# Attention on pairs of key tiles over two PSUM banks, and GpSimd's modulation work moved out of the attention stage

### Which function is being tuned?

```python
mod = (c_act @ w_ada[l] + b_ada[l])[:, None, :]            # w_ada: 1024 x 6144
shift1, scale1, gate1, shift2, scale2, gate2 = jnp.split(mod, 6, axis=-1)

h = rms_norm(x, mix_pre_g[l]) * (1.0 + scale1) + shift1
z = h @ w_in[l]                     # 8 query heads, 2 key/value heads of 64, Fourier part, gates
g_a = jax.nn.sigmoid(z[..., o4:o5] + b_gate[l, :D_MODEL])
g_f = jax.nn.sigmoid(z[..., o5:] + b_gate[l, D_MODEL:])
q = apply_rope(rms_norm(q, q_norm_g[l]), cos, sin)
k = apply_rope(rms_norm(k, k_norm_g[l]), cos, sin)
y_attn = block_attention(q, k, v) @ w_attn_branch[l]       # softmax(q k^T / 8) v, all 2048 keys
y_four = fourier_mix(f) @ w_fourier_branch[l]
y = (g_a * y_attn + g_f * y_four) @ w_out[l]
x = x + gate1 * rms_norm(y, mix_post_g[l])

h = rms_norm(x, ffn_pre_g[l]) * (1.0 + scale2) + shift2
u = depthwise_conv_centred(h @ w_up[l], conv_w[l], conv_b[l])
a, bval = jnp.split(u, 2, axis=-1)
y = (jax.nn.gelu(a, approximate=True) * bval) @ w_down[l]
x = x + gate2 * rms_norm(y, ffn_post_g[l])
```

### What was edited?

Attention goes by 64 pairs of key tiles. The scores of a pair lie in two neighbouring PSUM banks, three pairs take six banks; exp, p_hi and p_lo are one instruction for a pair (128x520), with three buffers each. All three value matmuls of a head go into one bank, 6 or 7 by turns, so the low values have zero columns at both sides as the high ones have ones; the second half of them lies where x_own was, which is loaded again later. VectorE makes p_hi of one pair in four.

Of the modulation, row blocks up to 33 (before: 28) are scaled by ScalarE and added by GpSimd in the gate stage, two for each block, through a ring of four buffers; blocks 34 to 39 are done by VectorE after the branches. GpSimd does no low parts of the gate, branch and output weights any more; VectorE does them all. The sums of the fourth part of the modulation stand at the start of attention.

```diff
-N_SCALED = 4 * KD - ADA_SLOTS - 1
+ADA_RING = 4
+N_SCALED = 4 * KD + 2
-S_BANKS, S_AHEAD = 5, 5
+PAIRS = NH * NT // 2
+PB = 3
-PF, PH = 6, 6
...
 def lo_on_pool(n):
-    return (W_Q <= n < W_UP and n % 2 == 1) or (W_UP <= n < W_DN and n % 4 == 3)
+    return (W_Q <= n < W_G and n % 2 == 1) or (W_UP <= n < W_DN and n % 4 == 3)
...
# SyncE, gate stage
         for j in range(2 * KD):
             w_load(W_G + SLOTS + j)
-            if j >= ADA_SLOTS:
-                if j < 2 * ADA_SLOTS:
-                    sp.wait_ge(s_qT, 4 * (j - ADA_SLOTS + 1))
-                ada_load(2 * KD + j - ADA_SLOTS)
-        for n in range(4 * KD - ADA_SLOTS, N_LATE):
+            for i in range(2 * j - 2, 2 * j) if j > 2 else range(ADA_RING) if j == 0 else ():
+                if 2 * KD + i < N_SCALED:
+                    ada_load(2 * KD + i)
+        sp.wait_ge(s_asum, 4)
+        for n in range(N_SCALED, N_SCALED + 3):
             ada_load(n)
         for n in range(W_B + SLOTS, NW):
             w_load(n)
+            if n == W_B + SLOTS:
+                for i in range(N_SCALED + 3, N_LATE):
+                    ada_load(i)
+                sp.dma_start(xo[:], io["x_own"]).then_inc(s_xo, 16)
...
# GpSimd, gate stage and attention
-        for j in range(W_B - W_G):
-            low.upto(W_G + j + AHEAD)
-            if j > ADA_SLOTS:
-                ada(2 * KD + j - ADA_SLOTS - 1)
-        for n in range(N_SCALED, N_LATE):
+        for n in range(2 * KD, N_SCALED):
             ada(n)
...
# ScalarE, attention
+        for g in range(PAIRS):
+            if g % NT == 7 and g > NT:
+                o_high(g // NT - 1)
+            if g in (12, 28, 44):
+                high.upto(W_B + 4 + (12, 28, 44).index(g))
+            act.wait_ge(s_qk, g + 1)
+            if g >= PB:
+                act.wait_ge(s_plo, g - PB + 1)
+            b = 2 * (g % PB)
+            act.activation(p_f[g % PB][:], ps[:, b:b + 2, 0:T], ACT.Exp, scale=HD ** -0.5).then_inc(s_exp, 1)
+            if g == 0:
+                neg_max_store(1, range(2, 3))
+            elif not high_on_dve(g - 1):
+                p_high(g - 1)
...
# VectorE, after the branches
-        low.upto(W_UP)
+        for i in range(N_LATE - N_SCALED):
+            low.upto(W_O + 6 + i)
+            ada_mixed(N_SCALED + i)
...
# TensorE, attention
-            n, first, last = NKV * j + h // 4, j == 0, j == NT - 1
-            two = lambda v, e: v[:, e - h % 2:e - h % 2 + 2, :].rearrange("p e d -> p (e d)")
-            hi, bank = two(v_hi, 1 + 2 * n), ps[:, 5 + h % 2, 0:T]
-            pe.matmul(ps[:, 7, 0:T], two(v_lo, 1 + n), p_hi[:, s % PH, :], start=first, stop=last)
-            pe.matmul(bank, hi, p_hi[:, s % PH, :], start=first, stop=False)
-            pe.matmul(bank, hi, p_lo[:, s % PH, :], start=False, stop=last).then_inc(s_pv, 1)
+            bank = ps[:, 6 + h % 2, 0:T]
+            for t in range(2):
+                n = NKV * (2 * jj + t) + h // 4
+                low, n_low = v_lo[n // NT], n % NT
+                two = lambda v, e: v[:, e - h % 2:e - h % 2 + 2, :].rearrange("p e d -> p (e d)")
+                first, last = jj == 0 and t == 0, jj == NT // 2 - 1 and t == 1
+                pe.matmul(bank, two(low, 1 + 2 * n_low), p_hi[:, g % PB, t], start=first, stop=False)
+                pe.matmul(bank, two(v_hi, 1 + 2 * n), p_hi[:, g % PB, t], start=False, stop=False)
+                m = pe.matmul(bank, two(v_hi, 1 + 2 * n), p_lo[:, g % PB, t], start=False, stop=last)
+            m.then_inc(s_pv, 1)
...
+        scores(0)
+        scores(1)
+        turn_neg_max(1, range(2, 3))
+        pe.wait_ge(s_nmq, 5)
+        ada_sums(3)
+        scores(2)
+        for g in range(PAIRS):
+            if g + PB < PAIRS:
+                scores(g + PB)
+            if g == NT // 2 - 1:
+                pe.wait_ge(s_mod, 4)
+            values(g)
```

More of the change, by code:

```diff
@@ L180, in program @@
     own_sq = at("own_sq", A_H, [P, KD, T])
-    p_hi, p_lo = (at(f"p_{n}", A_H + i * PH * T * 4, [P, PH, T], F32R) for i, n in enumerate(("hi", "lo")))
+    p_hi, p_lo = (at(f"p_{n}", A_H + i * PB * 2 * T * 4, [P, PB, 2, T], F32R) for i, n in enumerate(("hi", "lo")))
     A_A = A_H + 16640
@@ L199, in program @@
     xt_lo = [at(f"xt_lo{i}", o + 4 * KB, [P, KD, P], F32R) for i, o in enumerate(xt_at)]
+    a_st += [at(f"ada_ring{i}", A_X + 16640 + i * 4 * KB, [P, D]) for i in range(ADA_RING)]
+    a_st += [at(f"ada_mixed{i}", o, [P, D]) for i, o in enumerate((A_A, A_A + 4 * KB, A_A + ADA_SLOTS * 4 * KB, 42 * KB, 46 * KB, 50 * KB))]
     q_z = [at(f"q_z{i}", 16 * KB + i * 2 * KB, [P, FW]) for i in range(len(QT))]
@@ L227, in program @@
     s_x = [sem(f"x_pair_loaded{i}") for i in range(len(x_st))]
-    s_ast = [sem(f"ada_loaded{i}") for i in range(ADA_EARLY)]
+    s_ast = [sem(f"ada_loaded{i}") for i in range(N_ONCE + N_LATE - N_SCALED + ADA_SLOTS)]
     s_w = [sem(f"w_loaded{i}") for i in range(SLOTS)]
+    s_vzero = sem("v_lo_zeroed")
     s_wkv, s_out = sem("wkv_loaded"), sem("out_stored")
@@ L447, in ada @@
                 pool.wait_ge(s_ast[u], 16 * filled)
-                if k == 0 and i == 4:
-                    pool.wait_ge(s_asum, 2)
                 dst = st if k else acc
                 pool.tensor_scalar(dst[:], st[:], c_act[:, k:k + 1], 0.0, ALU.mult, ALU.add).then_inc(s_asp, 1)
-                pool.wait_ge(s_asp, n - N_SCALED + 1)
+                pool.wait_ge(s_asp, n - N_LATE + 1)
             if k:
@@ L462, in gpsimd @@
         pool.memset(neg_mx[:, 0:HD], 0.0).then_inc(s_nmset, 1)
-        for e in (0, 2 * NT + 1):
-            pool.memset(v_lo[:, e, :].bitcast(F32), 0.0)
+        pool.memset(v_lo[0][:, 0::2, :].bitcast(F32), 0.0)
         pool.memset(v_hi[:, 0::2, :].bitcast(F32), 1.0).then_inc(s_vset, 1)
@@ L467, in gpsimd @@
             xt_low(t)
+            if t == 3:
+                pool.wait_ge(s_xn, 1)
+                pool.memset(v_lo[1][:, 0::2, :].bitcast(F32), 0.0).then_inc(s_vzero, 1)
             if t == QUERIES_AFTER + 2:
@@ L665, in scalar, with neg_max_store @@
         k_high(NPAIR - 1)
-        def neg_max_store(g):
+        def neg_max_store(g, chunks):
             row = q2[HD:HD + 1].rearrange("p h q -> p (h q)")
-            for b, i in enumerate(range(0, TILES, 4)):
+            for b in chunks:
+                i = 4 * b
                 act.wait_ge(s_nmT, 3 * g + b + 1)
@@ L690, in scalar @@
             if j == NEG_AFTER:
-                neg_max_store(0)
-            if j > ADA_SLOTS:
-                ada_scaled(2 * KD + j - ADA_SLOTS - 1)
+                neg_max_store(0, range(3))
+            if j > 1:
+                for i in range(2 * j - 4, 2 * j - 2):
+                    if 2 * KD + i < N_SCALED:
+                        ada_scaled(2 * KD + i)
+        neg_max_store(1, range(2))
         def o_high(c):
@@ L697, in o_high, with p_high @@
             act.activation(o_hi[:, c, :], o_f[:, c, :], ACT.Copy).then_inc(s_ohi, 1)
[L699 to L720, removed]
+        def p_high(g):
+            act.wait_ge(s_exp, g + 1)
+            if g >= PB:
+                act.wait_ge(s_pv, g - PB + 1)
+            act.activation(p_hi[:, g % PB], p_f[g % PB][:], ACT.Copy).then_inc(s_pha, 1)
+        for g in range(PAIRS):
[4 more added lines that the diff above has]
+            act.wait_ge(s_qk, g + 1)
+            if g >= PB:
+                act.wait_ge(s_plo, g - PB + 1)
[5 more added lines that the diff above has]
+                p_high(g - 1)
+        if not high_on_dve(PAIRS - 1):
+            p_high(PAIRS - 1)
         o_high(3)
@@ L1001, in vector @@
                     k2_copy(dve, b)
+            elif j == 14:
+                modulation(2)
         neg_max(1)
-        modulation(2)
         def head_out(h, step):
-            o, s = (slice(0, HD), slice(HD, P)) if h % 2 == 0 else (slice(HD, P), slice(0, HD))
-            c, here = h // 2, o_f[o, h // 2, :]
+            o, sums = (slice(0, HD), slice(HD, P)) if h % 2 == 0 else (slice(HD, P), slice(0, HD))
+            c, bank = h // 2, 6 + h % 2
             if step == 0:
-                dve.wait_ge(s_pv, NT * (h + 1))
-                dve.tensor_copy(here, ps[o, 7, 0:T]).then_inc(s_rec, 1)
+                if h == 0:
+                    dve.wait_ge(s_add, ADDS_SCALED)
+                dve.wait_ge(s_pv, NT // 2 * (h + 1))
+                dve.tensor_copy(o_f[o, c, :], ps[o, bank, 0:T])
             elif step == 1:
@@ L1017, in head_out @@
                     dve.wait_ge(s_of, c)
[L1018 to L1024, removed]
+                dve.tensor_copy(o_rec[o], ps[sums, bank, 0:T]).then_inc(s_rec, 1)
+            elif h % 2 and step < 2 + REC_STEPS:
+                dve.wait_ge(s_rec, h + 1)
+                cols = slice((step - 2) * T // REC_STEPS, (step - 1) * T // REC_STEPS)
                 dve.reciprocal(o_rec[:, cols], o_rec[:, cols]).then_inc(s_recip, 1)
@@ L1032, in o_low, with p_low @@
             dve.tensor_tensor(o_lo[:, c, :], o_f[:, c, :], o_hi[:, c, :], ALU.subtract).then_inc(s_olo, 1)
```

(78 more changed lines are left out.)

56 lines of the change are left out of this document (38 added, 18 removed).

### What did one profiled run look like?

One profiled execution on the slowest core, in us unless ns is written; L12 is line 12 of the kernel. 1 busy time (PEld: TensorE's weight loads), 2 busy tenths in 40 slices (PEclk: granted clock), 3 DMA queues, 4 the chain that ended last, 5 costly groups with the idle time before them and its releaser, 6 DMA issues.

```text
span 749.8 us, 11096 instructions; the slowest of 8 cores (734.8 to 749.8 us)
## 1 busy us (share of the span) xinstructions
PE 629.6 (84%) x4194; PEld 574.4 (77%) x4194; DVE 522.3 (70%) x886; ACT 373.9 (50%) x720; POOL 243.0 (32%) x125
## 2 busy tenths in 40 slices
PE   0698498798678899976899999995979889999993
PEld 0598498678677676765789998884978889999992
DVE  1476634839983857659988879239799999995334
ACT  4753615423446435445488854444545455546430
POOL 0007315622322336458900014223253554110002
PEclk9998578687689869957599999885999999999997
DMA  8988922407304336534300015330665555555521
GB/s 258 290 266 228 314 59 88 138 0 225 113 23 137 122 115 203 179 98 136 113 1 2 1 57 169 113 113 1 225 197 180 173 195 184 169 158 170 179 85 56
DMA packets 28567, 103.71 MB, mean 138 GB/s; under 512 B 3937, under 2 KB 4706, under 8 KB 27106
## 3 DMA queue, kind: packets, MB, share of 16 engines
q1 hardware_dynamic: 28514, 103.00, 43.5%
HBM read 101.94 MB, written 1.05 MB: 137 GB/s over the span
## 4 chain that ended last, share of the span: by engine, by line
PE 43%; DVE 37%; ACT 7%; issue 6%; DMA 6%; SPq 1%; DVEq 0%; ACTq 0%
PE ps L94 10%; PE ps L96 9%; PE ps L95 9%; DVE w_lo L345 6%; DVE ff_lo L1140 4%; DMA x_pair<-in_x_pairs 4%; PE ps L1337 4%; DVE conv_b L1130 3%; PE ps L1405 3%; DVE p_lo L1039 3%; ACT w_hi L342 2%; PE ps L1198 2%; DVE conv_b L1136 2%; PE ps L1407 2%; PE ps L1406 2%
## 5 line engine op out<-in xcount | busy, mean ns | idle before, releaser
L94 PE MATMUL ps<-h_hi,w_hi 128*128 128x260 f32 x480 | 149.6, 312 | 18.5 <-DVE w_lo L345 10.4
L345 DVE TENSOR_TENSOR w_lo<-w_st,w_hi 128x1024 fp32r<-128x1024 f32 x77 | 101.2, 1322 | 67.5 <-ACT w_hi L342 67.1
L345 POOL TENSOR_TENSOR w_lo<-w_st,w_hi 128x1024 fp32r<-128x1024 f32 x29 | 73.9, 2549 | 222.1 <-ACT w_hi L342 222.1
L95 PE MATMUL ps<-h_lo,w_hi 128*128 128x260 f32 x480 | 141.7, 295 | 0.0
L96 PE MATMUL ps<-h_hi,w_lo 128*128 128x260 f32 x480 | 141.4, 294 | 0.0
L94 PEld LDWEIGHTS ps<-h_hi,w_hi 128*128 128x128 f32 x480 | 95.9, 200 | 40.7 <-issue 24.3
L342 ACT ACTIVATE w_hi<-w_st 128x1024 fp32r<-128x1024 f32 x106 | 110.4, 1049 | 15.0 <-DMA w_st<-in_w_stream 15.0
L96 PEld LDWEIGHTS ps<-h_hi,w_lo 128*128 128x128 f32 x480 | 96.8, 202 | 0.0
L95 PEld LDWEIGHTS ps<-h_lo,w_hi 128*128 128x128 f32 x480 | 96.6, 201 | 0.0
L1039 DVE TENSOR_TENSOR p_lo<-p_f,p_hi 128x260 fp32r<-128x260 f32 x128 | 73.1, 594 | 11.8 <-ACT p_hi L703 11.0
L439 POOL TENSOR_TENSOR xt_lo<-xt_st,xt_hi 128x1024 fp32r<-128x1024 f32 x16 | 40.5, 2551 | 74.5 <-ACT xt_hi L544 74.5
(11 more groups left out here) (221 smaller groups left out, 1636.2 us busy)
## 6 DMA issues: line engine op xcount, KB each, us to landing
w_st<-in_w_stream SPq DMA_DIRECT2D x106, 512.0 KB, 3.8
ada_st<-in_w_ada SPq DMA_DIRECT2D x28, 512.0 KB, 4.6
x_pair<-in_x_pairs SPq DMA_DIRECT2D x8, 1024.0 KB, 11.2
xt_st<-in_x_t SPq DMA_DIRECT2D x16, 512.0 KB, 4.8
ada_early<-in_w_ada SPq DMA_DIRECT2D x12, 512.0 KB, 8.1
ada_late<-in_w_ada SPq DMA_DIRECT2D x8, 512.0 KB, 5.1
pos<-in_pos SPq DMA_DIRECT2D x1, 1056.0 KB
x_own<-in_x_own SPq DMA_DIRECT2D x1, 1040.0 KB, 14.5
```

Source lines behind the costliest of these rows:

```text
L94: pe.matmul(out, w_hi, x_hi, start=first, stop=False)
L95: pe.matmul(out, w_hi, x_lo, start=False, stop=False)
L345: self.engine.tensor_tensor(w_lo[u][:], w_st[u][:], w_hi[u][:], ALU.subtract)\
```

### How long did it take before?

| what | value |
|---|---|
| time, median of 3 | 751.88 us (747.0 to 752.14) |
| profiled execution, span of its slowest core | 749.8 us (cores 734.8 to 749.8) |
| TensorE busy | 629.6 us (84%) |
| VectorE busy | 522.3 us (70%) |
| ScalarE busy | 373.9 us (50%) |
| GpSimd busy | 243.0 us (32%) |
| chain that ended last | TensorE 43%, VectorE 37%, ScalarE 7%, DMA 6% |
| p_lo, VectorE, 128x260 (line 1039) | x128, 73.1 us, mean 594 ns |
| exp, ScalarE, 128x260 (line 716) | x128, 49.7 us, mean 394 ns |
| p_hi, ScalarE, 128x260 (line 703) | x112, 47.4 us, mean 424 ns |
| ada_acc, GpSimd, 128x1024 (line 456) | x23, 55.0 us, mean 2392 ns |
| w_lo, GpSimd, 128x1024 (line 345) | x29, 73.9 us, mean 2549 ns |
| w_lo, VectorE, 128x1024 (line 345) | x77, 101.2 us, mean 1322 ns |

### What was expected?

The prediction took TensorE to set attention's settled rate, 10.8 us a head, with the first two heads slowed by VectorE waiting for GpSimd. It summed 751.9 - 18 - 3 + 5 + 1 to 735 us, between 725 and 747.

### What happened to the run time?

Change in run time: +0.5%.

The kernel got slightly slower: 753.53 us (median of 20 runs, 749.34 to 762.1) against 751.98 us for the kernel before (20 runs). The ratio is 1.005, with a 95% interval of 1.0027 to 1.0072. The profiled execution's slowest core has a span of 751.0 us; the other seven lie between 724.7 and 747.7 us, where before all eight lie between 734.8 and 749.8.

What follows compares the result with a forecast made beforehand.

Steps and rivals of the forecast that it cites:

- the gate stage: Gate stage ahead of attention: eight more low parts on VectorE and waits behind GpSimd's bursts mostly hide, costing 5 us.
- Attention: Attention stage: GpSimd's silence saves 18 us in the first two heads, one accumulator bank a head 3 us.
- GpSimd's silence: First two heads of attention: without GpSimd's modulation they cost about 22 us plus some 5 to fill the pipe; 18 us saved.
- the single accumulator bank: Start of each attention head: no wait for the shared bank, about 0.4 us a head, 3 us saved.
- VectorE as the limit: Gate stage, rival: low parts queue behind GpSimd, TensorE's clock falls in the gaps, costing 15 us; no separate chance given.
- strongest way to the other side: Whole kernel, rival: VectorE limits the gate stage and coarser pairs stall TensorE, giving 755 us; no separate chance given.
- coarse pairs: Attention, part of the rival: coarser pairs stall TensorE 1 us a head, 8 in all; the main forecast took no loss.
- Branch stage: Branch stage: VectorE's work nearly equals TensorE's for an output block; a cost of 1 us taken.

### Why was the prediction wrong?

The forecast was 735 us, faster by over 2%; the kernel took 753.53 us, slower by 0.5%. The step that failed is the gate stage: it was booked as a cost of 5 us and grew by 16.7 us. The main cause is that TensorE runs more of that stage at half clock (granted clock 0.77 instead of 0.89), after its 36 small units were put into eleven blocks of matmuls instead of twelve, beside additions of GpSimd that hold VectorE up. The sum also had a slip: 751.9 - 18 - 3 + 5 + 1 is 736.9 us and not 735, which changes nothing in the verdict. Judged step by step:

**Attention: right.** The text said that the first two heads take 45 us instead of 22 because GpSimd's operations hold VectorE up, and booked 18 us for GpSimd's silence and 3 us for the single accumulator bank, 21 in all. Attention fell from 113.1 to 90.45 us, by 22.65. With the kernel before and only GpSimd's attention work cut to one column, attention took 92.8 us and the kernel 728.5 us: 20.3 us are GpSimd, 2.35 us everything else that attention got. Waits of 2.6 us in all for the shared bank, still there in that run, are gone in the changed kernel, close to the 3 us booked; but waits of 2.5 us for the low parts of pairs are new there, and some 3 us of other waiting moved out of attention, so what the bank alone saved is not shown. What the text did not separate is how the 20 us come about: on core 7 they are half less waiting and half TensorE's clock, which was at 0.85 in attention before and 0.93 with GpSimd silent.

**The gate stage: wrong, and this is the main cause.** The text booked 5 us for eight more low parts on VectorE and its waits for GpSimd, as busy time that mostly hides, and nothing for the clock. The stage grew from 78.75 to 95.45 us (median of the cores), but its length times granted clock by only about 3 us (core 0: 69.7 to 73.1), and part of that is the turning of the last maxima with its wait of 3.1 us, which attention had before. The other 13 to 14 us are TensorE at half clock: a granted clock of 0.77 over the stage against 0.89. What brings this about is, first, a line of the diff that the sum never touched. The largest score of each query is found in 36 units, each a pair of half-height matmuls whose sums VectorE then reduces; they were spread over twelve blocks of gate matmuls, three to a block, and are now put into eleven, some with four and the last with none. Two runs show it, one in each direction. With the units over twelve blocks again, and nothing else undone, the changed kernel took 741.9 us (ratio to before 0.9859, against 1.005) and the stage 86.8 us, at the same busy time of VectorE and GpSimd. The same line put alone into the kernel before made it slower, 759.4 us against 751.9 (ratio 1.0104, 1.0076 to 1.0131), and its stage 89.1 us; there the stretches at half clock that begin 11 to 13 us behind the first unit lasted 30 to 41 us on six cores, against 3 to 20 us.

**VectorE as the limit: partly right.** The text's strongest way to the other side gave 755 us, close to the outcome, with 15 us lost in the gate stage because low parts queue behind GpSimd and TensorE's clock falls in the gaps. It had the right stage, size and final link, the clock. Its way there is what happens on three of the eight cores, the slowest among them: on core 7 a low part took 2.77 us instead of 1.23 beside GpSimd's additions, TensorE waited 2.19 us, and the clock was then at half for 51 us. With GpSimd's additions in the gate stage cut to one column that fall is gone from all cores, the stage was 82.3 us, still with eleven blocks, and two executions took 734.3 and 745.3 us. So in the changed kernel either remedy alone, twelve blocks or GpSimd's additions cut, gives back more than half of what the stage lost. In the kernel before, eleven blocks alone brought a loss with GpSimd's work as it was; whether GpSimd's new order would do so by itself no run shows. Half of the gate low parts put back on GpSimd left the stage at 93.35 us, but two executions took 739.9 and 746.7 us, some 10 us less than the changed kernel. VectorE's load thus has a share in the time that the stage's median does not show, and its size stays open. The other half of that way, coarse pairs that stall TensorE by 8 us, did not happen: a head takes 10.7 us against 10.8, so its 755 us came near partly by luck.

**What is left of the stage.** With twelve blocks, and the last maxima formed ahead of the low part that waits for the last gate's weights, TensorE's wait ahead of their turning was 0.8 to 1.5 us instead of 3.1, the stage 83.0 and the kernel 737.4 us. Some 2 to 3 of the 4.3 us between 83.0 and 78.75 are that wait and the turning, which the kernel before has inside attention.

**Branch stage: small, as the text said, with the other sign.** The text booked a cost of 1 us; last value to reciprocal took 58.2 us against 59.05. There is a new wait in it. The late modulation blocks and x_own stand in SyncE's order behind a weight load that needs a slot of the branch stage, and so they all go out at its start, in front of the weights. In the chain of waits of core 7 of the changed kernel (start us, us, what):

```profile
447.95 0.88 SPq L374
448.87 0.81 SPq L444
449.73 12.54 DMA w_st<-in_w_stream
462.29 1.06 ACT w_hi L361
```

This core and one other took 61.4 and 61.8 us for the stage, the other six 56.8 to 59.0. No run moved these loads, so what that wait costs in the end stays open.

**The slowest core.** The metric is the slowest of eight cores that run the same work. In the profiled execution the changed kernel's cores differ more (724.7 to 751.0 us against 734.8 to 749.8), and the slowest is one with a gate stage of 102.1 us. Over many executions the difference between slowest and fastest core is 22.2 us on average against 17.9. But the mean core is also 1.0 us slower (742.1 against 741.1 us) where the slowest is 1.7 us slower, so the spread adds little: gain and loss cancel on the average core already.

### What carries over to other kernels?

Read every line of a diff that moves matmuls about, also when no operation is added: where a stage of TensorE mixes runs of full products with half-height matmuls that wait for a reduction, their spacing can decide for how long the clock stays halved. Price such a stage by length times granted clock, core by core, before booking terms of busy time: here that product grew by about 3 us and the stage by 16.7. Fix the boundaries of stages by the same work on both sides, or a step that crosses them looks like a loss in one and a gain in the other. And compare a profiled execution with the spans of all the others before reading sums of microseconds from it.

### What did the runs show of the hardware?

- GpSimd's 1024-element operations stretch VectorE's small ones in SBUF: p_lo on 128x260 has a median of 0.428 us and a longest of 2.595 us in the kernel before, and all the long ones fall while GpSimd works; with GpSimd's operations there cut small, the longest was 1.08 us (core 7).
- In the kernel before, the changed one and the old kernel with eleven blocks, TensorE's clock fell to half on all cores within 2 us of a wait of 2.4 to 2.5 us for VectorE. That is not the only way. In the other runs it fell on eight cores about 2 us behind the first unit, after a wait of 1.2 us, and later falls came beside waits of 3.1 us, of about 2.1 us, and also with no wait of over 0.5 us near them.
- How long it stays down is what the kernels differ in. In the kernel before (core 0) it came back between these two units, 14 us after the fall; twelve product matmuls stand between them:

```profile
263.75 1.20 PE L1337 MATMUL ps<-k_hi_lo,q_hi_hi 64*116 64x512 f32 x2
267.78 0.79 PE L1337 MATMUL ps<-k_hi_lo,q_hi_hi 64*116 64x512 f32 x2
```

  In the changed kernel (core 0) the block of four units begins sooner, nine product matmuls stand at that place, and the clock is still at half behind them; it returned 34 us after the fall:

```profile
266.57 1.20 PE L1377 MATMUL ps<-k_hi_lo,q_hi_hi 64*116 64x512 f32 x2
269.95 1.20 PE L1377 MATMUL ps<-k_hi_lo,q_hi_hi 64*116 64x512 f32 x2
...
286.95 1.20 PE L1377 MATMUL ps<-k_hi_lo,q_hi_hi 64*116 64x512 f32 x2
...
290.97 0.72 PE L1377 MATMUL ps<-k_hi_lo,q_hi_hi 64*116 64x512 f32 x2
```

  Other runs of twelve did not bring it back, as between the units at 272.62 and 276.64 us of the old kernel with eleven blocks. So these rows give no rule, and what decides stays open.
- In those stretches the profile counts TensorE as busy for 15.00 of 15 us, with weight loads busy for 10.2 to 10.5 (core 0 of the changed kernel). The Trainium skill, TensorE: Matmul & The Clock Gate, Part 1, says that "the default state is throttled, and activity releases the throttle". The fall after a wait agrees with it; a clock that stayed down for 34 us at a busy share of 1.00 is not explained by it if that share is read as the activity. The same page of the Trainium skill, in its section on a second failure mode of the clock gate, tells of a kernel whose clock went up and down because TensorE idled for short moments between groups of matmuls. Whether the units are such places is not shown: behind each pair, the timeline of weight loads in the changed kernel has an idle time of 0.67 us at half clock, but the matmuls are recorded without a gap.
